# Two trunk layers of a diffusion backbone on one core: a shorter start, half-height products, turned expert strips, and normalizations fed output by output

## The edit

It does these things, and nothing else.

1. Start. 8 instead of 12 tiles of w_ada stand first (`ADA_FIRST = ADA_TILES // 3`). Of the constants only 8 columns are loaded then; the rest comes behind the first two projection tiles. Two more early pairs stand in layer 0's second stream. Slots of layer 0 are counted on by 8.
2. Half-height products. Scores and RWKV matrices take 64 partitions for each head, both heads beside each other, instead of 128 with a mask; VectorE no longer multiplies by the mask, and the state's products take two heads at once.
3. Wide experts. The weights stand still and the tokens move, so the hidden product comes out turned: no `turn_hidden` and no ACT copy in wide passes.
4. Normalizations. The last product's loops are exchanged (output chunk outside), so that VectorE may start on the first chunks; ACT makes the odd chunks of hT, VectorE the even ones.

```diff
-ADA_FIRST = ADA_TILES // 2
+ADA_FIRST = ADA_TILES // 3
...
+            for n in range(RING):
+                ada_first(n)
+            sp.dma_start(cst[:, 0:8], ins["cst"][:, 0:8]).then_inc(sem("cst_in"), 16)
+            for name, dst in [("xT", xT), ("bada", bada), ("lnp", lnp), ("rv", rv)]:
+                sp.dma_start(dst[:], ins[name]).then_inc(sem("params_in"), 16)
...
+                    if l == 0 and i == 2:
+                        sp.dma_start(cst[:, 8:], ins["cst"][:, 8:]).then_inc(sem("cst_in"), 16)
...
                 elif st == 0:
                     project(l, ["gate0"])
+                elif l == 0:
+                    early_pair()
...
-                        mm(bank[2 + c][:, :], Bc[d][:, c, :], KR[d][:, c, :, :, :], start=True, stop=True)
-                        mm(bank[4 + c][:, :], KcR[d][:, c, :], KR[d][:, c, :, :, :], start=True, stop=True)
+                        for first, source in ((2, Bc), (4, KcR)):
+                            for i in range(2):
+                                half = slice(64 * i, 64 * i + 64)
+                                mm(bk(first + i, 2, 256)[:, c, :], source[d][half, c, :], KR[d][half, c, :, :],
+                                   start=True, stop=True)
...
-                    for i in range(2):
-                        v.scalar_tensor_tensor(KR[d][:, :, 0, i, :], kapT[:, :, cols], hm[:, i:i + 1],
-                                               Ep[d][:, :, 1, :], ALU.mult, ALU.mult)
-                        v.scalar_tensor_tensor(KR[d][:, :, 1, i, :], rT[:, :, cols], hm[:, i:i + 1],
-                                               Ep[d][:, :, 0, :], ALU.mult, ALU.mult)
+                    mul(KR[d][:, :, 0, :], kapT[:, :, cols], Ep[d][:, :, 1, :])
+                    mul(KR[d][:, :, 1, :], rT[:, :, cols], Ep[d][:, :, 0, :])
...
                     last.then_inc(sem("u_done"), 1)
+                if st == 1 and l == 0:
+                    early_pair()
...
+            def last_rows(out, weights, x):
+
+                for m in range(KC):
+                    for c in range(2):
+                        last = mm(out(m), weights[:, c, P * m:P * m + P], x[:, c, :],
+                                  start=False, stop=(c == 1), skip_group_check=True)
+                    if m in (1, 3, 5):
+                        last.then_inc(sem("ln_f"), 1)
+                return last
...
-                    acc(out, [(x[:, c, :], m8(tile)[:, c, :]) for c in range(KC)]).then_inc(done, 1)
+                    for h in range(2):
+                        last = acc(out[:, P * h:P * h + P],
+                                   [(m8(tile)[:, c, P * h:P * h + P], x[:, c, :]) for c in range(KC)])
+                    last.then_inc(done, 1)
...
+                for c in range(4 if n < 3 else 0):
+                    m = 2 * c + 1
+                    act.wait_ge(sem("ln_normed"), 4 * n + c + 1)
+                    for st in range(2):
+                        cols = slice(P * st, P * st + P)
+                        last = af(hT[:, m, cols], yLN[:, m, cols], ACT.Identity, bias=hgb[:, n, 1, m, st:st + 1],
+                                  scale=hgb[:, n, 0, m, st:st + 1])
+                    last.then_inc(sem("h_act"), 1)
```

More of the change, by code:

```diff
@@ L478, in unit_loads @@
                         l = int(kind == "moe")
-                        last = max(i for i in range(MIX_TILES[l]) if i % RING == s)
+                        last = max(i for i in range(MIX_TILES[l]) if mix_slot(l, i) == s)
                         sp.wait_ge(sem("tile_used"), MIX_BASE[l] + last + 1)
@@ L502, in _ @@
             sp.wait_ge(sem("h_ready"), 16)
+            sp.wait_ge(sem("h_act"), 12)
             for s in range(RING):
-                last = max(i for i in range(MIX_TILES[1]) if i % RING == s)
+                last = max(i for i in range(MIX_TILES[1]) if mix_slot(1, i) == s)
                 sp.wait_ge(sem("tile_used"), MIX_BASE[1] + last + 1)
@@ L675, in attention_and_inputs @@
                 for j in range(4):
-                    mm(bank[4 + j][:, :], qL[:, j, :], kxL[:, :, :], start=True, stop=True)
+                    for g in range(2):
+                        mm(bk(4 + 2 * g + j // 2, 2, 256)[:, j % 2, :], qL[64 * g:64 * g + 64, j, :],
+                           kxL[64 * g:64 * g + 64, :], start=True, stop=True)
                 for j in range(4):
-                    last = mm(bk(2 + j // 2, 2, 256)[:, j % 2, :], qT[:, j, 0:P], kxP[:, :, :], start=True, stop=True)
+                    for g in range(2):
+                        last = mm(bk(2 + g, 4, P)[:, j, :], qT[64 * g:64 * g + 64, j, 0:P],
+                                  kT[64 * g:64 * g + 64, 0:P], start=True, stop=True)
                 last.then_inc(sem("scores_done"), 1)
@@ L791, in rwkv_stream @@
                     pe.wait_ge(sem(f"inv_T{d}"), k * LEVELS)
-                    for h in range(4):
-                        c, i = h // 2, h % 2
-                        out = bank[2 + d][:, 64 * h:64 * h + 64]
-                        pairs = [(AKQ[d][:, c, 0, i, :], Vn[:, st, 64 * h:64 * h + 64])]
+                    for c in range(2):
                         if st == 1:
-                            pairs.append((KR[d][:, c, 0, i, :], s0c[:, 2 * d + c, :]))
-                        last = acc(out, pairs)
+                            mm(bank[2 + d][:, P * c:P * c + P], KR[d][:, c, 0, :], s0c[:, 2 * d + c, :, :],
+                               start=True, stop=False, skip_group_check=True)
+                        for i in range(2):
+                            h = 2 * c + i
+                            last = mm(bank[2 + d][:, 64 * h:64 * h + 64], AKQ[d][:, c, 0, i, :],
+                                      Vn[:, st, 64 * h:64 * h + 64], start=(st == 0), stop=True, skip_group_check=True)
                     last.then_inc(sem("x_done"), 1)
@@ L805, in rwkv_stream @@
                     last.then_inc(sem("u_done"), 1)
+                if st == 1 and l == 0:
+                    early_pair()
                 pe.wait_ge(sem("nu_ready"), 2 * k)
                 for c in range(2):
[L808 to L810 removed]
+                    out = bk(6, 2, P)[:, c, :]
+                    if st == 1:
                         for d in range(2):
[L812 to L816 removed]
+                            mm(out, s0c[:, 2 * d + c, :, :], KR[d][:, c, 1, :], start=(d == 0), stop=False,
+                               skip_group_check=True)
+                    for d in range(2):
+                        for source, weights in ((Vn[:, st, :], AKQ[d]), (nU[d], MTQ[d])):
+                            for i in range(2):
+                                h = 2 * c + i
+                                last = mm(out[64 * i:64 * i + 64], source[:, 64 * h:64 * h + 64], weights[:, c, 1, i, :],
+                                          start=(st == 0 and d == 0 and source is not nU[d]),
+                                          stop=(d == 1 and source is nU[d]), skip_group_check=True)
                 last.then_inc(sem("y_done"), 1)
@@ L1777, in layer_norm @@
                 for m in range(KC):
+                    if m in (0, 2, 4) and not last_norm:
+                        dve.wait_ge(sem("ln_f"), 3 * n + m // 2 + 1)
+                    elif m == 6 and half == 0:
+                        dve.wait_ge(sem("tile_used"), tile_number(l, "out3"))
+                    elif m == 6 and not last_norm:
+                        dve.wait_ge(sem("dense_d_used"), DENSE_UNITS)
                     for st in range(2):
```

151 lines of the change are left out of this document (75 added, 76 removed).

## What the kernel has to compute

```python
mod = (silu(cvec) @ P['w_ada'][l] + P['b_ada'][l])          # sh1, sc1, g1, sh2, sc2, g2: 6 x 1024
mix = token_mixer(x * (1.0 + sc1) + sh1, P, l, ctx)         # attention, RWKV-7, GLA; gates; w_out
x = layer_norm(ALPHA * x + g1 * mix, ln1_g, ln1_b)
h = x * (1.0 + sc2) + sh2
f = dense_ffn(h) if l % 2 == 0 else moe_ffn(h)              # SwiGLU 2816; top-2 of 8 experts, 3584 each
x = layer_norm(ALPHA * x + g2 * f, ln2_g, ln2_b)
```

## The kernel as it stood

| | us |
|---|---|
| median of 3 runs | 2065.25 (2064.94 to 2067.51) |
| the profiled execution, its own time | 2065.61 |
| its span | 2063.8 |
| TensorE busy | 1962.5 (95%) |
| VectorE busy | 464.5 (23%) |
| ACT busy | 253.3 (12%) |

### Its profile

How to read it: one execution, slowest core, us unless ns; L and a number is a source line. 1 busy time by engine, 2 the same in 40 slices (tenths; PEclk the granted TensorE clock), 3 DMA queues, 4 the chain that set the end, 5 groups by cost and what they waited for, 6 DMA issues and landing times.

```text
span 2063.8 us, 25323 instructions
## 1 busy us (share of the span) xinstructions
PE 1962.5 (95%) x10904; PEld 1457.8 (71%) x10904; DVE 464.5 (23%) x984; ACT 253.3 (12%) x525; POOL 11.6 (1%) x24
## 2 busy tenths in 40 slices
PE   6999899998999989989998999999999999999996
PEld 3776668887888868788887766666666666577653
DVE  0244334222000033555333200000111000200103
ACT  0121113101000012221301100000000000000001
POOL 0000000000000000000000000000000000000000
PEclk8999999999999999999998899999999999999999
DMA  9436463323334343201230899999999999988794
GB/s 394 170 116 245 166 245 139 128 102 123 152 133 168 133 157 123 93 24 42 82 104 0 334 421 421 421 420 421 421 421 421 421 420 422 421 328 297 264 419 171
DMA packets 73565, 510.95 MB, mean 248 GB/s; under 512 B 9202, under 2 KB 10674, under 8 KB 11892
## 3 DMA queue, kind: packets, MB, share of 16 engines
q1 hardware_dynamic: 72820, 508.76, 62.3%
q0 software_dynamic: 640, 0.66, 0.1%
HBM read 507.68 MB, written 1.70 MB: 247 GB/s over the span
## 4 chain that ended last, share of the span: by engine, by line
PE 55%; DMA 5%; DVE 2%; ACT 0%; SPq 0%; issue 0%; ACTq 0%; DVEq 0%
PE bank L583 22%; PE bank L1037 10%; PE bank L1051 7%; DMA area<-in_moe 5%; PE bank L1061 5%; PE bank L904 3%; PE bank L788 1%; PE bank L773 1%; PE bank L1072 1%; PE bank L927 1%; PE bank L1044 1%; SPq L499 0%; PE bank L752 0%; PE bank L778 0%; PE bank L753 0%; DVE area L1463 0%
## 5 line engine op out<-in xcount | busy, mean ns | idle before, releaser
L583 PE MATMUL bank<-hT,area 128*128 128x256 f32 (+1 forms) x2080 | 460.8, 382 | 9.4 <-DVE hT L1468 9.4
L583 PEld LDWEIGHTS bank<-hT,area 128*128 128x128 f32 (+1 forms) x2080 | 392.4, 190 | 73.1 <-issue 11.5
L583 PE MATMUL bank<-area,mixer 128*128 128x256 f32 (+1 forms) x1408 | 309.5, 375 | 1.0 <-ACT mixer L1417 1.0
L583 PEld LDWEIGHTS bank<-area,mixer 128*128 128x128 f32 (+1 forms) x1408 | 256.5, 188 | 51.1 <-issue 20.6
L1037 PE MATMUL bank<-area,mixer 128*64 128x256 f32 x2240 | 255.2, 381 | 4.4 <-DMA area<-in_moe 4.4
L1037 PEld LDWEIGHTS bank<-area,mixer 128*64 128x64 f32 x2240 | 160.7, 137 | 97.9 <-issue 29.8
L1463 DVE TENSOR_TENSOR hT<-hT,bank 128x256 f32<-128x256 f32 x154 | 64.8, 421 | 717.4 <-ACT hT L1394 579.5
L1051 PE MATMUL bank<-area,hT 128*128 128x512 f32 x336 | 154.1, 601 | 0.5 <-ACT hT L1424 0.5
L1061 PE MATMUL bank<-area,hT 128*64 128x512 f32 x560 | 127.6, 597 | 2.7 <-DMA area<-in_moe 2.2
L1051 PEld LDWEIGHTS bank<-area,hT 128*128 128x128 f32 x336 | 61.4, 190 | 72.4 <-issue 71.0
L596 PE MATMUL bank<-area,cS 128*32 128x256 f32 x768 | 92.8, 398 | 18.9 <-DMA area<-in_ada 18.9
(11 more groups left out here) (290 smaller groups left out, 1430.3 us busy)
## 6 DMA issues: line engine op xcount, KB each, us to landing
area<-in_moe SPq DMA_DIRECT2D x336, 1024.0 KB, 24.0
area<-in_mix SPq DMA_DIRECT2D x62, 1024.0 KB, 4.9
area<-in_ada SPq DMA_DIRECT2D x48, 1024.0 KB, 6.8
area<-in_dense SPq DMA_DIRECT2D x33, 1024.0 KB, 6.7
cst<-in_cst SPq DMA_DIRECT2D x1, 2125.5 KB, 11.6
xT<-in_xT SPq DMA_DIRECT2D x1, 1024.0 KB, 21.0
out_yT<-xT SPq DMA_DIRECT2D x4, 256.0 KB, 2.5
mixer<-in_wbB SPq DMA_DIRECT2D x2, 256.0 KB
```

Of the source, the lines that this page charges most:

```text
L583: last = mm(out, a, b, start=(n == 0), stop=(n == len(pairs) - 1), **kw)
```

## Timing with the edit

Change in run time: -2.3%.

The changed kernel takes 2019.04 us (median of 4 runs, 2013.75 to 2022.93), the kernel before 2065.1 us beside it (4 runs, 2063.43 to 2067.51). The ratio is 0.9774, with a 95% interval of 0.975 to 0.9799. The forecast was 2018, with a range of 2004 to 2036. The profiled execution took 2018.66 us, its span is 2016.8 us: 47.0 less than before.

A forecast was written before the change was run, and what follows sets the result against it. TensorE was taken to bound nearly everything, except DMA at the start, VectorE in RWKV streams and normalizations, and DMA beside TensorE in alternating expert units. Terms summing to -47.5 us took 2065.6 to 2018, range 2004 to 2036.

The forecast's parts named there:

- Start, -13: Before the first projection: fewer bytes ahead of tiles 6 and 7 let it start at 36.1 instead of 49.3 us.
- Moved pairs, +3.8: Layer 0's second stream: the pair before the decays costs nothing, the one between U and y adds 3.8 us.
- RWKV matrices, -17: RWKV streams: each direction's matrices take 2.5 instead of 4.49 us, and the second stream's cold stretch goes; 17 us less.
- TensorE is full in layer 1: RWKV matrices of layer 1: TensorE has no pauses there, so a direction's shorter matrices count on the path.
- rival in which row halves don't overlap: RWKV matrices and scores: half-height products gain no parallelism, those terms fall to -2.3 and 0, 2036 us; chance 0.10.
- Scores, -3.2: Attention scores: half-height products take 3.6 instead of 5.2 us, 1.6 us less in each layer.
- X and y, -5.6: Products X and y of the RWKV streams: fewer or half-height MATMULs save 2.8 us a layer.
- Normalizations, -12: Three normalizations: VectorE starts under the last product and ACT shares the scaling of hT, saving 3.9 us each.
- Experts, -0.5: Expert stage: dropped transposes outweigh slightly longer wide strips, but full DMA takes most of it; about 0.5 us less.
- rival of weight loads: Wide expert strips: twice the weight loads, coming one by one, make strips 6.1 us, about 2238 us in all; chance 0.03.
- a gain by the clock: Third normalization and router: the clock stays at its upper level, part of a rival at 2000 to 2008 us; chance 0.09.
- The first expert tile: Start of the expert stage: its first tile would be asked for near 1097 us, before at 1144.25.

## Review

### Why the prediction was right

The time came out 1 us from the forecast, and by the mechanisms that it named. That it is 1 us and not 5 is in part luck: the same program spread over 11 us in 14 runs (median 2018.9), and several terms were off against each other. Point by point:

- **Start, -13:** measured -12.5. The moment, 27.7, was met (27.77); the pair was slower than 5.57 (6.22). The two pairs make 7.2 of it and the constants 5.3, as the run with twelve tiles showed.
- **Moved pairs, +3.8:** measured +4.1 and 0. The first filled the stop as foreseen and took the low clock behind it away.
- **RWKV matrices, -17:** measured -4.1 - 5.8 - 3.6 - 3.7 = -17.2. Its parts were off against each other: 2.37 instead of 2.5 per direction, but in layer 1 a direction had taken 862.60 - 858.28 = 4.32 us before and not 4.49, and the second stream's cold stretch stayed there. The sentence that TensorE is full in layer 1 was a misreading: it stopped for 3.57 us at 926.06, where the same gain as in layer 0 lay. The rival in which row halves don't overlap is refuted by 0.108 us a MATMUL. The Trainium skill's "TensorEngine Tiling (Array Packing)", Key Properties, was followed in both halves: the 0.108 us agree that tiles work in parallel, and a change of mode, which it says drains the engine, cost 0.1 us here, so 2.37 us have no room for a drain of several tenths.
- **Scores, -3.2:** measured -2.3 twice, -4.7. The scores take 2.82 us instead of the 3.6 that were put down: the full overlap of the matrices holds here too, and the bound of 2.6 that had been named lies 0.2 below.
- **X and y, -5.6:** measured -0.5 - 0.9 - 0.9 - 0.5 - 1.6 = -4.4. y was put at 2.7 and takes 3.2 (303.79 to 306.95, the last group's start and its 16 MATMULs at 0.055): its full products stand in two groups of four MATMULs between the half ones, and the groups take 0.62 and 0.64 us up to the next start instead of 4 x 0.112 = 0.45. The changes between kinds of tile, a tenth each, were not in the term.
- **Normalizations, -12:** measured -4.0, -2.4 and -5.6, together -12. The size for one, 3.9, was met in the first. ACT's two operations took 0.88 us instead of 0.6 and still lay beside VectorE's. In the second, whose first product runs at the lower clock after the change as well, TensorE itself is slow there, and half the gain does not arrive. The third gained the same up to the end of the router: 1091.26 - 1013.56 = 77.7 us instead of 1133.86 - 1052.11 = 81.75, so 4.05. The other 1.5 lie behind it, where the clock comes up sooner: the eight MATMULs after the transposes take 1.04 us (at 1094.79) instead of 1.85 (at 1137.59). Without them the three would have stayed 1.5 short of 12.
- **Experts, -0.5:** measured -1.6 in this trace, and 1.35 us between medians when alone, within its uncertainty of none. The term had a pair of units 0.11 us shorter; where no tile is late it became 0.28 shorter (21.77 to 21.49), for two narrow strips without the transpose between them take 1145.73 - 1138.72 = 7.01 us instead of 1168.68 - 1161.11 = 7.57, so the transpose had cost 0.56 with its changes and not 0.37. Over 27 pairs that is 7.6 us, of which 1.0 is left (609.57 to 608.59 us from the first wide down product to the 28th): DMA is full there (421 GB/s). A looped unit takes 10.58 instead of 10.56.
- **The rival of weight loads** is refuted: 0.112 us over 64 MATMULs with a load each. The Trainium skill's rule in "TensorE: Matmul & The Clock Gate", Part 3, that a load overlaps products in flight only with another row group, does not hold by itself for these products; the same Part also names a background weight buffer, into which loads are pulled ahead, and with that the 0.112 us agree.
- **What was not in the sum:** two products of layer 1 at a lower clock, `cv` +1.7 and a gate +1.4, and the last mean at the upper clock for longer, -1.2. The prediction named only a gain by the clock. The first expert tile was asked for at 1100.6, not 1097: these 3.1 us are most of the difference, and the experts' stage and the end gave back 2.3 of them. That the point was met to 1 us owes something to this.

### What to carry to other kernels

Where two heads share the partitions and a mask picks one, issue half-height products for both, alternating: each pair takes the time of one (0.108 us a MATMUL against 0.216), and the mask goes too; in blocks, a direction took 3.34 us instead of 2.37. Count 0.1 us for each change between kinds of tile. Work that can stand anywhere belongs into a stop of TensorE, where it cost nothing here and the clock stayed up behind it: there one pair was free and gave back 2.2 us, a like pair between U and y cost 4.1. Before a gain in TensorE's work is counted, ask whether DMA is full in that stage: of 7.6 us saved, 1.0 arrived.

### What the runs showed that had not been expected

- The same program has its clock fall at different places from run to run: `cv` at 801 took 8.85 us and the gate product at 951 8.59 in the first trace (2018.66 us), both about 7.2 in the quickest (2014.49 us; 0.219 us a MATMUL). In the traces of the kernel before and of the experts' part alone neither was slow; in that of the half-height products alone both were. Why the clock falls at one of these places and not at another was not found.
- A gate product can be slow 60 us after the last stop of over a microsecond, with TensorE busy in between: clock 0.83 in the window at 950, 1.00 from 940 to 951. In between TensorE waited only twice, 0.5 us each time. Without the stop at 891 it was not slow in either trace; with it, in six of seven.
- Row halves in blocks overlap in part: 3.34 us, neither 2.37 nor 4.3, for a MATMUL on the free half started four MATMULs ahead of its turn.
- A run can meet its expected time by other terms than the expected ones: twelve tiles at the start cost 6.5 us for 6.8, with 7.3 for 10 at the start and 2.2 at a stop that nobody had counted.
